# One layer of a hybrid SSD and attention encoder in float32: the 256 tokens in four pieces ahead of the weights, the key and value chunks in a row, and three places for high halves

## The chip, the cores and the metric

The kernel runs on one Trainium2 chip, launched on 8 cores. The odd cores leave at once (their span is 7 us); cores 0, 2, 4 and 6 each compute 64 of the 256 tokens. The metric is the device time in microseconds of the slowest core; lower is better.

## The reference

One layer (DEPTH 1) on 256 tokens of 2048 features, everything in float32:

```python
proj = x @ w_in
z, xbc, dt, q, k, v, ga, gb = jnp.split(proj, IN_SPLITS, axis=-1)
xbc = jax.nn.silu(causal_depthwise_conv(xbc, conv_w, conv_b))
xs, bm, cm = jnp.split(xbc, ...)                     # 4096, 8 x 128, 8 x 128
dt = jax.nn.softplus(dt + dt_bias); a = -jnp.exp(a_log)
y = ssd_chunked(xs per head, dt, a, bm, cm) + d_skip * xs   # 64 heads, 8 groups
y = y * silu(z); y = y * rsqrt(mean(y*y per group) + eps) * ssd_norm_w
y_att = sliding_window_sink_attention(q, k, v, sinks)       # 32 query, 8 key heads
merged = sigmoid(ga) * (y @ w_pa) + sigmoid(gb) * (y_att @ w_pb)
h = merged @ w_o
x = layer_norm(ALPHA * x + h)
x = layer_norm(ALPHA * x + swiglu(x))                       # hidden 5632
```

## The kernel before

Each active core owns 64 tokens and works on a window of 256 that ends with them: the window's earlier tokens are needed for the state, the convolution and the keys. All weights, some 350 MB, are read by every core, once.

**Chunks.** The weights come in 343 chunks of 2048 columns by 128 partitions (1.049 MB), a few narrower. There are four kinds. A *light* (`wide`) chunk multiplies the core's own 64 tokens (stationary, `x_own` in the first part) with two rows of tiles: 8 matmuls of 128x64 by 128x512 at line 589. A *heavy tall* chunk computes 128 features of `xbc` for all 256 tokens, split in a high and a low half of the float32 mantissa: ScalarE writes the high part of the weights into `w_hi` (line 804), VectorE the low part over the ring (line 1087), and TensorE does 16 pairs of matmuls, 512 and 256 columns (lines 626 and 628). The *one-pass tall* chunk (f = 1 of each group) is not split (line 646, 16 matmuls that the trace lists as 32). The `dt` chunk (1152 columns) is split like a tall one and is multiplied at lines 626 and 628 too, the eight *kv* chunks are split and take 12 matmuls each (lines 673 to 675). x itself is split into `x_hl` (lines 794 and 1078).

**Halves.** Every split is done in two halves of 1024 columns (`dt`: 576). `w_hi` has two places, one for each half, so that the high part of half m of a chunk can be written only when half m of the split chunk before it has been used (`wait_half_free`). The low part goes to its own place in the ring.

**Order.** `schedule()` writes one list of steps that every engine walks through in order: 6 light chunks, x_split, dt_split, dt, kv_split 0, dt_sum; then for each n of 8: kv n, the split of the next one (after the last: of tall 0,0), and one light chunk; the turn of the keys; then for eight groups g and six f: tall (g, f), the split of a following one, the convolution, further steps of the mixer (step_sizes, decay, scores, q_turn and so on), and light chunks, LIGHTS[g] of them in a group. What is left of the light ones (gates' and output projections, the feed-forward net) follows. After f = 0 the split that follows is that of (g, 2), and it stands behind the convolution and the other steps.

**Loads.** `load_plan` joins chunks to loads of at most 4096 columns (2.097 MB) and lays them in a ring of 10 chunks. A load waits until the chunks that lay in its place have been used (`chunk_used`, counted by TensorE). The first six and every even load are issued on SP's queue, the others on GpSimd's. SP first issues `pack` (constants and small parameters, 434.5 KB), then the whole x window (2048 KB), then the loads. VectorE copies the own tokens and three before them out of the window into `x_own`.

Of the kernel before, what the change touches and what calls it, by code (L numbers as in the profile page):

```python
# [7 lines left out]
F32 = mybir.dt.float32  # L8
# [5 lines left out]
P = 128  # L14
# [63 lines left out]
PART_K = 2 * KT // PARTS  # L78
FIRST_LIGHTS = 6
LIGHTS = [13, 13, 13, 13, 12, 12, 11, 11]  # L80

# [35 lines left out]
def schedule():  # L117
# [128 lines left out]
def load_plan(chunk_steps):  # L246
# [30 lines left out]
def hybrid_trunk(nc, a, out):  # L277
# [6 lines left out]
    with ExitStack() as ctx:  # L284
# [20 lines left out]
        x_raw = sbuf("x_raw", 2, KT // 2, SEQ, at=window_place)  # L305
        x_tm = sbuf("x_tm", 2, 2, GROUP_W)
# [79 lines left out]
        consts_landed, params_landed = sem("consts_landed"), sem("params_landed")  # L386
        x_landed, x_own_ready = sem("x_landed"), sem("x_own_ready")
        x_hi_done, x_lo_done = sem("x_hi_done"), sem("x_lo_done")
# [146 lines left out]
        def _(pe):  # L535
# [24 lines left out]
            def wide_chunk(c, w, k):  # L560
                last = k == WIDE_CHUNKS[w] - 1
                if w == W_Q and k == 0:
                    pe.wait_ge(x_own_ready, 1)
                if k == 0 and w >= 2 and w not in (W_O, W_O + 1, W_DOWN, W_DOWN + 1):
# [45 lines left out]
            def split_half(m, *chunk):  # L610

                done = 2 * split_index[chunk] + m + 1
                pe.wait_ge(hi_done, done)
                pe.wait_ge(lo_done, done)
                cols = half_columns(chunk[0], m)
                return w_hi[:, m, :], lo_of(chunk_of[chunk])[:, cols]
# [35 lines left out]
            for kind, c, t, details in steps:  # L652
                if kind == "dt":

                    pe.wait_ge(x_hi_done, 2)
                    pe.wait_ge(x_lo_done, 2)
                    split_products(y_ps, SSD_HEADS, "dt")
# [127 lines left out]
        def _(act):  # L785
            A = nc.scalar.activation

            act.wait_ge(consts_landed, 16)
            A(exp_alog[:], a_log, ACT.Exp).then_inc(alog_exp, 1)
            for kind, c, t, details in steps:  # L790
                if kind == "x_split":
                    for n in range(2):
                        act.wait_ge(x_landed, 16)
                        A(x_hl[:, KT // 2 * n:KT // 2 * (n + 1), 0, :], x_raw[:, n], ACT.Copy).then_inc(x_hi_done, 1)
                elif kind in ("dt_split", "kv_split", "tall_split"):
                    chunk = (kind.removesuffix("_split"),) + details
                    weights, index = weights_of(chunk_of[chunk]), split_index[chunk]
                    wait_landed(act, places[chunk_of[chunk]][0])
                    if index == 0:
                        act.wait_ge(x_lo_done, 2)  # L800
                    for m in range(2):
                        wait_half_free(act, index, m)
                        cols = half_columns(chunk[0], m)
                        A(w_hi[:, m, 0:cols.stop - cols.start], weights[:, cols], ACT.Copy).then_inc(hi_done, 1)  # L804
# [105 lines left out]
        def _(dve):  # L910
# [124 lines left out]

            dve.wait_ge(consts_landed, 16)
            dve.wait_ge(x_landed, 16)
            V.tensor_copy(x_own[:], x_raw[:].rearrange("p n k t -> p (n k) t")[:, :, SEQ - OWN - REACH:SEQ]).then_inc(x_own_ready, 1)
            for kind, c, t, details in steps:
                if kind == "dt_sum":  # L1040
                    dve.wait_ge(dt_low, 1)
                    V.tensor_tensor(proj[0:SSD_HEADS], y_ps[0:SSD_HEADS, 0:SEQ], low[0:SSD_HEADS, 0, :], ALU.add
                                    ).then_inc(dt_summed, 1)
                elif kind == "step_sizes":
                    step_sizes(turn_of["dt_turn",])
                elif kind == "decay_sums":
# [27 lines left out]
                elif kind == "x_split":  # L1074
                    for n in range(2):
                        dve.wait_ge(x_hi_done, n + 1)
                        x = x_hl[:, KT // 2 * n:KT // 2 * (n + 1)]
                        V.tensor_tensor(x[:, :, 1, :], x_raw[:, n], x[:, :, 0, :].bitcast(F32), ALU.subtract
                                        ).then_inc(x_lo_done, 1)
                elif kind in ("dt_split", "kv_split", "tall_split"):  # L1080
                    chunk = (kind.removesuffix("_split"),) + details
                    weights, index = weights_of(chunk_of[chunk]), split_index[chunk]
                    for m in range(2):
                        dve.wait_ge(hi_done, 2 * index + m + 1)
                        cols = half_columns(chunk[0], m)
                        n = cols.stop - cols.start
                        V.tensor_tensor(lo_of(chunk_of[chunk])[:, cols], weights[:, cols], w_hi[:, m, 0:n].bitcast(F32), ALU.subtract  # L1087
                                        ).then_inc(lo_done, 1)
                elif kind == "decay":
# [208 lines left out]
```

## Time and profile before

| | us |
|---|---|
| time, median of 3 runs | 981.26 (974.53 to 983.56) |
| the profiled execution: time | 975.63 |
| its spans, cores 0, 2, 4, 6 | 969.3, 972.0, 973.9, 967.8 |
| core 4: TensorE busy | 858.1 (88%) |
| core 4: VectorE, ScalarE busy | 328.4, 233.0 |
| core 4: bytes moved by DMA | 354.57 MB, mean 364 GB/s |
| core 4: the chain that ended last | TensorE 61%, DMA 33%, VectorE 3% |

The profiled execution is read on its slowest core, core 4. A share of busy time is a mean over stages that have different limits; which engine is the limit has to be read stage by stage, from the slices and windows of the span. The view of issues to landing tells how long a load took from the moment its queue issued it until it had landed, the wait behind earlier loads of the queue included.

### The profile page before, as it was taken

To read this page: it belongs to the slowest core of one execution; us is meant where nothing else is said; L and a number is where in the kernel's file an instruction comes from. 1 tells how busy PE (TensorE), PEld (TensorE's weight loads), DVE (VectorE), ACT (ScalarE), POOL (GpSimd) and SP (SyncE) were. 2 spreads that over 40 slices of the span, in tenths; PEclk is the share of its full clock that TensorE was granted. 3 is DMA by queue.
4 is the path that set the end of the run, shared out by engine and by line. 5 is a ranking of instruction groups with operands and counts; after the bars stand their busy time and mean duration, and the time that the engine had idled before them with its cause. 6 is when DMAs were issued, how large, how long until landed. Compare 5 with 4: busy or idle time off the path is not lost.

```text
span 973.9 us, 10642 instructions; the slowest of 8 cores (6.7 to 973.9 us)
## 1 busy us (share of the span) xinstructions
PE 858.1 (88%) x4520; PEld 451.9 (46%) x4520; DVE 328.4 (34%) x524; ACT 233.0 (24%) x332; POOL 46.4 (5%) x97
## 2 busy tenths in 40 slices
PE   3898999999999899999999998879777777777776
PEld 1455666665666576666666643322222222332222
DVE  2355645646647248555574621010000000000001
ACT  2344423534444325442342410001000000000000
POOL 1000000000000000000000000000000000000000
PEclk9999999999999979999999999979999999999998
DMA  8999798887797858888878899999999999999994
GB/s 359 424 428 413 286 340 343 329 333 294 306 366 282 324 192 332 307 341 313 321 296 335 332 397 430 426 404 426 429 427 428 430 427 427 427 428 429 427 428 179
DMA packets 25183, 354.57 MB, mean 364 GB/s; under 512 B 2800, under 2 KB 2800, under 8 KB 3504
## 3 DMA queue, kind: packets, MB, share of 16 engines
q1 hardware_dynamic: 13392, 186.38, 47.1%
q0 software_dynamic: 11744, 167.52, 42.9%
q8 instruction: 36, 0.59, 0.2%
q14 instruction: 11, 0.09, 0.0%
HBM read 353.36 MB, written 0.52 MB: 363 GB/s over the span
## 4 chain that ended last, share of the span: by engine, by line
PE 61%; DMA 33%; DVE 3%; issue 1%; ACT 1%; SPq 0%; DVEq 0%
DMA ring_sb<-weights 33%; PE wide_ps L589 28%; PE tall_ps L626 15%; PE tall_ps L628 7%; PE tall_ps L646 3%; PE turn_ps L548 1%; PE y_ps L727 1%; PE tall_ps L673 1%; PE tall_ps L674 1%; PE turn_ps L701 1%; PE tall_ps L675 1%; DVE w_lo_sb L1087 1%; ACT w_hi_sb L804 0%; PE turn_ps L745 0%; PE y_ps L626 0%
## 5 line engine op out<-in xcount | busy, mean ns | idle before, releaser
L626 PE MATMUL tall_ps<-x_hl_sb,w_hi_sb 128*128 128x512 f32 x640 | 232.8, 406 | 4.1 <-DVE w_lo_sb L1087 3.9
L589 PE MATMUL wide_ps<-ring_sb,x_t_sb 128*64 128x512 f32 (+1 forms) x768 | 163.2, 569 | 43.8 <-DMA ring_sb<-weights 41.9
L628 PE MATMUL tall_ps<-x_hl_sb,w_lo_sb 128*128 128x256 f32 x640 | 180.3, 282 | 0.0
L1087 DVE TENSOR_TENSOR w_lo_sb<-ring_sb,w_hi_sb 128x1024 fp32r<-128x1024 f32 (+1 forms) x98 | 117.6, 1214 | 178.0 <-ACT w_hi_sb L804 177.5
L589 PE MATMUL wide_ps<-ring_sb,x_own_sb 128*64 128x512 f32 x640 | 148.7, 606 | 18.0 <-DMA ring_sb<-weights 18.0
L626 PEld LDWEIGHTS tall_ps<-x_hl_sb,w_hi_sb 128*128 128x128 f32 x640 | 121.0, 189 | 64.1 <-issue 35.3
L804 ACT ACTIVATE w_hi_sb<-ring_sb 128x1024 fp32r<-128x1024 f32 (+1 forms) x98 | 100.9, 1047 | 117.0 <-PE tall_ps L628 63.2
L589 PEld LDWEIGHTS wide_ps<-ring_sb,x_t_sb 128*64 128x64 f32 x768 | 52.0, 138 | 151.2 <-DMA ring_sb<-weights 73.9
L628 PEld LDWEIGHTS tall_ps<-x_hl_sb,w_lo_sb 128*128 128x128 f32 x640 | 121.6, 190 | 0.0
L589 PE MATMUL wide_ps<-ring_sb,hidden_t_sb 128*64 128x512 f32 (+2 forms) x368 | 81.7, 592 | 22.4 <-DMA ring_sb<-weights 22.4
L589 PEld LDWEIGHTS wide_ps<-ring_sb,x_own_sb 128*64 128x64 f32 x640 | 42.9, 138 | 98.9 <-issue 94.3
L481 POOL DMA_DIRECT2D ring_sb<-weights x82 | 43.5, 530 | 899.4 <-PE wide_ps L589 674.0
L1162 DVE TENSOR_TENSOR hidden_sb<-gate_h_sb,wide_ps 128x512 f32<-128x512 f32 (+1 forms) x6 | 3.9, 642 | 207.3 <-PE wide_ps L589 207.3
L980 DVE SCALAR_TENSOR_TENSOR conv_sb<-proj_sb,pack_sb,conv_sb 128x255 f32<-128x255 f32 (+1 forms) x144 | 64.8, 450 | 5.1
L589 PE MATMUL wide_ps<-ring_sb,y_t_sb 128*64 128x512 f32 x256 | 59.6, 611 | 4.7 <-DMA ring_sb<-weights 4.0
L589 PEld LDWEIGHTS wide_ps<-ring_sb,hidden_t_sb 128*64 128x64 f32 x368 | 25.3, 140 | 78.3 <-issue 41.6
L1014 DVE BATCH_NORM_STATS2 quad_tuples_sb<-wide_ps 128x6 f32<-128x512 f32 x4 | 2.8, 698 | 143.3 <-PE wide_ps L589 143.3
L646 PEld LDWEIGHTS tall_ps<-x_own_sb,ring_sb 128*128 128x128 f32 x256 | 32.4, 209 | 9.8 <-issue 9.8
L646 PE MATMUL tall_ps<-x_own_sb,ring_sb 128*128 128x67 f32 x256 | 33.6, 295 | 3.3 <-DMA ring_sb<-weights 3.3
L589 PE MATMUL wide_ps<-ring_sb,merged_t_sb 128*64 128x512 f32 x128 | 31.0, 617 | 6.0 <-DMA ring_sb<-weights 5.3
L589 PEld LDWEIGHTS wide_ps<-ring_sb,y_t_sb 128*64 128x64 f32 x256 | 17.6, 139 | 39.2 <-issue 32.3
L887 ACT ACTIVATE hidden_t_sb<-turn_ps 128x512 f32<-128x512 f32 (+1 forms) x6 | 3.4, 561 | 131.4 <-PE turn_ps L548 131.4
(165 smaller groups left out, 520.9 us busy)
## 6 DMA issues: line engine op xcount, KB each, us to landing
ring_sb<-weights SPq DMA_DIRECT2D x85, 2048.0 KB, 17.9
ring_sb<-weights POOLq DMA_DIRECT2D x79, 2048.0 KB, 16.3
x_raw_sb<-x_win SPq DMA_DIRECT2D x1, 2048.0 KB, 8.3
ln_par_sb<-ln_rows SPq DMA_DIRECT2D x1, 2048.0 KB, 17.3
ring_sb<-weights SPq DMA_DIRECT2D x1, 1600.0 KB, 25.0
ring_sb<-weights SPq DMA_DIRECT2D x1, 1024.0 KB, 19.3
ring_sb<-weights POOLq DMA_DIRECT2D x1, 1024.0 KB, 17.7
ring_sb<-weights POOLq DMA_DIRECT2D x1, 512.0 KB, 13.7
```

The source lines that it names most:

```text
L481: eng.dma_start(ring[:, at:at + width], src).then_inc(landing(n), 16)
L548: mm = pe.transpose(turn(t)[:, P * n:P * n + P], tile, ident[:])
L589: mm = pe.matmul(wide(w)[OWN * j:OWN * j + OWN, first:first + n], stationary(w, PER * k + i), weights[:, at:at + n], start=k == 0 and i == ...
L626: pe.matmul(bank, hi[:, cols], x.rearrange("p o t -> p (o t)"), start=m == 0 and k == 0, stop=False, skip_group_check=True)
L628: mm = pe.matmul(bank[:, 0:SEQ], lo[:, cols], x[:, 0, :], start=False, stop=m == 1 and k == KT // 2 - 1, skip_group_check=True)
L646: mm = pe.matmul(bank[:, 0:REACH + OWN], weights[:, P * k:P * k + P], x_own[:, k, :], start=k == 0, stop=k == KT - 1)
L673: pe.matmul(tall_ps[:, n, :], x[:, 0, :], hi[:, cols], start=k == 0, stop=False)
L674: pe.matmul(tall_ps[:, n, :], x[:, 0, :], lo[:, cols], start=False, stop=False)
L675: mm = pe.matmul(tall_ps[:, n, :], x[:, 1, :], hi[:, cols], start=False, stop=k == KT - 1)
L804: A(w_hi[:, m, 0:cols.stop - cols.start], weights[:, cols], ACT.Copy).then_inc(hi_done, 1)
L980: ins = V.scalar_tensor_tensor(acc, u, taps[tap], acc, ALU.mult, ALU.add)
L1087: V.tensor_tensor(lo_of(chunk_of[chunk])[:, cols], weights[:, cols], w_hi[:, m, 0:n].bitcast(F32), ALU.subtract).then_inc(lo_done, 1)
```

## The change

- The x window comes in four pieces of 512 KB (`PIECES`), each with its own semaphore: two ahead of the first load, two behind it. `pack` is issued behind load 3.
- `x_own` is loaded from an input of its own (549 KB, behind load 4) and no longer copied by VectorE.
- The steps begin with x_split 0, x_split 1, dt_half 0, x_split 2, x_split 3, dt_half 1, dt; the matmuls of `dt` wait for two pieces in each half. The six light chunks ahead of them and the eight among the kv chunks are gone; LIGHTS has them in the eight groups, 112 in all where there were 98.
- The loads of dt, kv 0 and kv 1 hold one chunk each (`lone`), so the first loads are dt; kv 0; kv 1; kv 2 and 3; kv 4 and 5; kv 6 and 7; tall (0,0) and a light chunk.
- `w_hi` has three places (`HALVES`), used in turn: a half waits for the half three before it.
- ScalarE's exponential of a_log is done in the step step_sizes rather than first of all.

```diff
-FIRST_LIGHTS = 6
-LIGHTS = [13, 13, 13, 13, 12, 12, 11, 11]
+PIECES = 4
+HALVES = 3
+LIGHTS = [16, 14, 14, 14, 14, 14, 13, 13]
...
-    lights(FIRST_LIGHTS)
-    add("x_split")
-    add("dt_split")
+    for m in range(2):
+        add("x_split", 2 * m)
+        add("x_split", 2 * m + 1)
+        add("dt_half", m)
     add("dt", chunk=True)
     add("kv_split", 0)
     add("dt_sum")
...
-        lights(1)
     add("k_turn", turns=1)
...
-    lone = set(range(total - len(LAST_COLS) - 1, total))
+    lone = {0, 1, 2} | set(range(total - len(LAST_COLS) - 1, total))
...
-        w_hi = sbuf("w_hi", 2, HALF, dtype=F32R)
+        w_hi = sbuf("w_hi", HALVES, HALF, dtype=F32R)
...
         def wait_half_free(eng, index, m):
 
-            if index and m == 0:
-                eng.wait_ge(half_used, index)
-            elif index:
-                wait_chunk(eng, split_chunks[index - 1][1])
+            used = 2 * index + m - HALVES
+            if used >= 0 and used % 2 == 0:
+                eng.wait_ge(half_used, used // 2 + 1)
+            elif used >= 0:
+                wait_chunk(eng, split_chunks[used // 2][1])
+
+        def high(index, m):
+            return w_hi[:, (2 * index + m) % HALVES, :]
...
-            sp_eng.dma_start(pack[:], a["pack"]).then_inc(consts_landed, 16)
-            sp_eng.dma_start(x_raw[:].rearrange("p n k t -> p (n k t)"), a["x_win"]).then_inc(x_landed, 16)
+            def window_piece(n):
+                cols = KT // PIECES * SEQ
+                sp_eng.dma_start(x_raw[:, n].rearrange("p k t -> p (k t)"), a["x_win"][:, cols * n:cols * (n + 1)]
+                                 ).then_inc(x_landed[n], 16)
+
+            window_piece(0)
+            window_piece(1)
...
                 if not by_pool(n):
                     begin_load(sp_eng, n)
+                if n == 0:
+                    window_piece(2)
+                    window_piece(3)
+                if n == 3:
+                    sp_eng.dma_start(pack[:], a["pack"]).then_inc(consts_landed, 16)
+                if n == 4:
+                    sp_eng.dma_start(x_own[:].rearrange("p k t -> p (k t)"), a["x_own"]).then_inc(x_own_ready, 16)
...
                 for m in range(2):
+                    if chunk[0] == "dt":
+                        pe.wait_ge(x_hi_done, PIECES // 2 * (m + 1))
+                        pe.wait_ge(x_lo_done, PIECES // 2 * (m + 1))
                     hi, lo = split_half(m, *chunk)
...
-            act.wait_ge(consts_landed, 16)
-            A(exp_alog[:], a_log, ACT.Exp).then_inc(alog_exp, 1)
...
                 elif kind == "step_sizes":
+                    act.wait_ge(consts_landed, 16)
+                    A(exp_alog[:], a_log, ACT.Exp).then_inc(alog_exp, 1)
                     act.wait_ge(sp_arg, 1)
...
-            dve.wait_ge(x_landed, 16)
-            V.tensor_copy(x_own[:], x_raw[:].rearrange("p n k t -> p (n k) t")[:, :, SEQ - OWN - REACH:SEQ]).then_inc(x_own_ready, 1)
```

## Rows read from the trace of the kernel before

**Rows 1.** The page's 40 slices of 24.3 us: DMA in tenths, and GB/s.
```profile
DMA  8999798887797858888878899999999999999994
GB/s 359 424 428 413 286 340 343 329 333 294 306 366 282 324 192 332 307 341 313 321 296 335 332 397 430 426 404 426 429 427 428 430 427 427 427 428 429 427 428 179
```

**Rows 2.** Windows: length, busy PE, PEld, DVE, ACT, POOL, then clock, DMA share, GB/s.
```profile
50.00:60.00 10.00, 10.00 (x44) 5.55 (x43) 4.90 (x4) 4.46 (x5) 0.53 (x1) 1.00 1.01 434
...
151.90:212.50 60.60, 60.60 (x333) 39.07 (x331) 34.77 (x57) 24.66 (x38) 2.64 (x5) 1.00 0.85 329
...
320.00:340.00 20.00, 17.07 (x89) 9.33 (x87) 6.85 (x12) 7.74 (x13) 1.06 (x2) 1.00 0.83 301
340.00:360.00 20.00, 17.87 (x137) 14.69 (x138) 7.36 (x14) 4.27 (x6) 0.00 (x0) 0.74 0.53 197
```

**Rows 3.** Source line 481, one load of SP and one of GpSimd: issue, then landing.
```profile
L481 SPq DMA_DIRECT2D ring_sb<-weights x1: 327/327/327, 22.1 to 22.1; - x1
DMA to landing us min/median/max: 22.5/22.5/22.5
...
L481 POOL DMA_DIRECT2D ring_sb<-weights x1: 712/712/712, 30.0 to 30.0; - x1
...
DMA to landing us min/median/max: 14.8/14.8/14.8
```

**Rows 4.** Groups by line: the two halves of a split, busy and mean ns.
```profile
L1087 DVE TENSOR_TENSOR w_lo_sb<-ring_sb,w_hi_sb 128x1024 fp32r<-128x1024 f32 (+1 forms) x98 | 117.6, 1214 | 178.0 <-ACT w_hi_sb L804 177.5
L804 ACT ACTIVATE w_hi_sb<-ring_sb 128x1024 fp32r<-128x1024 f32 (+1 forms) x98 | 100.9, 1047 | 117.0 <-PE tall_ps L628 63.2 <-DMA ring_sb<-weights 31.6 <-PE tall_ps L675 16.8
```

**Rows 5.** Timeline of TensorE and ScalarE, 56 to 100 us: start, us, what, idle before.
```profile
56.14 1.94 PE L589 MATMUL wide_ps<-ring_sb,x_own_sb 128*64 128x512 f32 x8
58.01 0.50 PE L673 MATMUL tall_ps<-w_hi_sb,x_hl_sb 128*128 128x512 f32 x1
...
61.00 1.94 PE L589 MATMUL wide_ps<-ring_sb,x_own_sb 128*64 128x512 f32 x8
...
75.66 0.60 ACT L813 ACTIVATE k_tm_sb<-tall_ps 128x512 f32<-128x512 f32 x1 [3.80 <-PE tall_ps L675]
...
79.10 0.47 PE L626 MATMUL tall_ps<-x_hl_sb,w_hi_sb 128*128 128x512 f32 x1 [1.02 <-DVE w_lo_sb L1087]
...
84.91 3.65 PE L589 MATMUL wide_ps<-ring_sb,x_own_sb 128*64 128x512 f32 x16
...
97.68 0.47 PE L626 MATMUL tall_ps<-x_hl_sb,w_hi_sb 128*128 128x512 f32 x1 [1.81 <-DVE w_lo_sb L1087]
...
99.85 0.63 PE L626 MATMUL tall_ps<-x_hl_sb,w_hi_sb 128*128 128x512 f32 x1
```

**Rows 6.** The chain that ended last, in order of time: start, us, what.
```profile
4.82 24.96 DMA ring_sb<-weights
...
148.34 3.58 PE wide_ps L589 x16
151.92 3.72 PE tall_ps L646 x32
...
342.13 7.06 PE tall_ps L646 x32
```

**Rows 7.** Timeline of the first 21 us.
```profile
11.27 3.71 ACT L794 ACTIVATE x_hl_sb<-x_raw_sb 128x2048 fp32r<-128x2048 f32 x2 [4.64 <-DMA x_raw_sb<-x_win]
...
13.22 4.49 DVE L1078 TENSOR_TENSOR x_hl_sb<-x_raw_sb,x_hl_sb 128x2048 fp32r<-128x2048 f32 x2 [1.15 <-ACT x_hl_sb L794]
...
16.29 1.97 PE L589 MATMUL wide_ps<-ring_sb,x_own_sb 128*64 128x512 f32 x4 [16.29 <-DMA ring_sb<-weights]
...
20.57 0.15 PEld L589 LDWEIGHTS wide_ps<-ring_sb,x_own_sb 128*64 128x64 f32 x2 [0.58 <-issue]
```

**Rows 8.** DMA view, 160 to 180 and 300 to 320 us: issues, KB, us to landing.
```profile
ring_sb<-weights SPq DMA_DIRECT2D x2, 2048.0 KB, 9.7
...
ring_sb<-weights POOLq DMA_DIRECT2D x2, 2048.0 KB, 26.7
```

More of the change, by code:

```diff
@@ L301, in hybrid_trunk @@
         mixer_only = list(place)
[L302 removed]
+        w_hi = sbuf("w_hi", HALVES, HALF, dtype=F32R)
         x_hl = sbuf("x_hl", KT, 2, SEQ, dtype=F32R)
         window_place = list(place)
[L305 removed]
+        x_raw = sbuf("x_raw", PIECES, KT // PIECES, SEQ, at=window_place)
         x_tm = sbuf("x_tm", 2, 2, GROUP_W)
@@ L386, in hybrid_trunk @@
         consts_landed, params_landed = sem("consts_landed"), sem("params_landed")
-        x_landed, x_own_ready = sem("x_landed"), sem("x_own_ready")
+        x_landed, x_own_ready = [sem(f"x_landed{n}") for n in range(PIECES)], sem("x_own_ready")
         x_hi_done, x_lo_done = sem("x_hi_done"), sem("x_lo_done")
@@ L562, in wide_chunk @@
                 if w == W_Q and k == 0:
-                    pe.wait_ge(x_own_ready, 1)
+                    pe.wait_ge(x_own_ready, 16)
                 if k == 0 and w >= 2 and w not in (W_O, W_O + 1, W_DOWN, W_DOWN + 1):
@@ L615, in split_half @@
                 cols = half_columns(chunk[0], m)
-                return w_hi[:, m, :], lo_of(chunk_of[chunk])[:, cols]
+                return high(split_index[chunk], m), lo_of(chunk_of[chunk])[:, cols]
             def split_products(bank, step, *chunk):
                 for m in range(2):
+                    if chunk[0] == "dt":
+                        pe.wait_ge(x_hi_done, PIECES // 2 * (m + 1))
+                        pe.wait_ge(x_lo_done, PIECES // 2 * (m + 1))
                     hi, lo = split_half(m, *chunk)
@@ L786, in _, with split_high @@
             A = nc.scalar.activation
-            act.wait_ge(consts_landed, 16)
-            A(exp_alog[:], a_log, ACT.Exp).then_inc(alog_exp, 1)
+            def split_high(chunk, m):
+                weights, index = weights_of(chunk_of[chunk]), split_index[chunk]
+                wait_landed(act, places[chunk_of[chunk]][0])
+                wait_half_free(act, index, m)
+                cols = half_columns(chunk[0], m)
+                A(high(index, m)[:, 0:cols.stop - cols.start], weights[:, cols], ACT.Copy).then_inc(hi_done, 1)
             for kind, c, t, details in steps:
                 if kind == "x_split":
[L792 to L800, printed above, removed]
+                    n = details[0]
+                    act.wait_ge(x_landed[n], 16)
+                    A(x_hl[:, KT // PIECES * n:KT // PIECES * (n + 1), 0, :], x_raw[:, n], ACT.Copy).then_inc(x_hi_done, 1)
+                elif kind == "dt_half":
+                    split_high(("dt",), details[0])
+                elif kind in ("kv_split", "tall_split"):
                     for m in range(2):
-                        wait_half_free(act, index, m)
-                        cols = half_columns(chunk[0], m)
-                        A(w_hi[:, m, 0:cols.stop - cols.start], weights[:, cols], ACT.Copy).then_inc(hi_done, 1)
+                        split_high((kind.removesuffix("_split"),) + details, m)
                 elif kind == "dt_sum":
@@ L1034, in layer_norm, with split_low @@
                                            ).then_inc(ln_out, 1)
-            dve.wait_ge(consts_landed, 16)
-            dve.wait_ge(x_landed, 16)
-            V.tensor_copy(x_own[:], x_raw[:].rearrange("p n k t -> p (n k) t")[:, :, SEQ - OWN - REACH:SEQ]).then_inc(x_own_ready, 1)
+            def split_low(chunk, m):
+                weights, index = weights_of(chunk_of[chunk]), split_index[chunk]
+                dve.wait_ge(hi_done, 2 * index + m + 1)
+                cols = half_columns(chunk[0], m)
+                V.tensor_tensor(lo_of(chunk_of[chunk])[:, cols], weights[:, cols],
+                                high(index, m)[:, 0:cols.stop - cols.start].bitcast(F32), ALU.subtract).then_inc(lo_done, 1)
             for kind, c, t, details in steps:
@@ L1044, in _ @@
                 elif kind == "step_sizes":
+                    dve.wait_ge(consts_landed, 16)
                     step_sizes(turn_of["dt_turn",])
@@ L1074, in _ @@
                 elif kind == "x_split":
[L1075 to L1082, printed above, removed]
-                    for m in range(2):
[L1084 to L1088, printed above, removed]
+                    n = details[0]
+                    dve.wait_ge(x_hi_done, n + 1)
+                    x = x_hl[:, KT // PIECES * n:KT // PIECES * (n + 1)]
+                    V.tensor_tensor(x[:, :, 1, :], x_raw[:, n], x[:, :, 0, :].bitcast(F32), ALU.subtract
+                                    ).then_inc(x_lo_done, 1)
+                elif kind == "dt_half":
+                    split_low(("dt",), details[0])
+                elif kind in ("kv_split", "tall_split"):
+                    for m in range(2):
+                        split_low((kind.removesuffix("_split"),) + details, m)
                 elif kind == "decay":
@@ L1285 @@
             "x_win": window.reshape(P, -1),
+            "x_own": np.ascontiguousarray(window[:, :, SEQ - OWN - REACH:]).reshape(P, -1),
             "pack": np.concatenate([constants(core), feat, np.repeat(sinks, OWN, axis=0)] + vectors + [keys], axis=1),
```

2 lines of the change are left out of this document (removed).

## The prediction

> **What bounds the kernel now.** I read the slices of the page first [rows 1]. The reader is to see two regimes. In the first four slices (to about 97 us) and from slice 24 on (about 570 us) the DMA engines are busy all the time at 424 to 430 GB/s: there the weights' arrival sets the time. Between them they move about 325 GB/s and are 80 to 88% busy. The windows [rows 2] say what fills that middle: in 151.9 to 212.5 TensorE is busy for every microsecond, at full clock. So the middle is bound by TensorE, the last 400 us by the DMA. At the passage from one to the other the ring is full, and the rest of the weights then takes a fixed time. Hence the rule for this change: the end moves by what TensorE's last tall chunk moves, and that moves only by TensorE's idle and slow time ahead of it. The count of chunks up to there is the same: 6 + 8 + 98 light ones before, 0 + 0 + 112 after.
>
> Next I read the first 100 us. Times are from the start of the span.
>
> **Prices of the pieces.** Loads queued from the start land one after another without a gap: the load issued at 4.8 us lands 25.0 later, at 29.8 [rows 6]. By then pack (0.445 MB), x (2.097), three loads of 2.097 and one of 1.638 had moved, 10.47 MB, so landing = 5.4 us + MB / 0.429. A light chunk is 1.79 us of TensorE (two are 3.58) and 1.049 MB, 2.44 us of DMA; a kv chunk is 2.9 to 3.0 us (58.01 to 61.00, where the next light one starts; the pair's period is 61.00 - 56.14 = 4.86); a heavy tall chunk 5.8 (79.10 to 84.91), the one-pass tall chunk 3.72 [rows 5, 6]. The split of one half costs 1.05 us on ScalarE, then 1.22 us on VectorE for 1024 columns [rows 4].
>
> **What the start is now.** x lands as one piece at 11.3, and x_own has to be copied from it; TensorE's first matmul is at 16.29, and its first four take 1.97 us where eight take 1.94 later: the 1.2 GHz level, after it had done nothing, and until 20.57 by the gaps between its weight loads (0.58 us in front of that one, half of it later) [rows 5, 7]. Six light chunks at 4.9 us a pair keep it waiting on the DMA, the dt chunk waits until 29.8 and then for the split of its first half (576 columns, 0.6 us on ScalarE and 0.7 on VectorE by the rates above), about 31.4; and a kv chunk and a light chunk take 4.86 us together, against 4.89 us for their bytes. The tall chunk (0,0) begins at 79.10 [rows 5].
>
> **The start after, step by step.** Landings by the formula: piece 0 at 6.6, piece 1 at 7.9, dt (0.590 MB) 9.2, pieces 2 and 3 at 10.4 and 11.7, kv 0 14.1, kv 1 16.6, kv 2-3 21.4, pack 22.5, kv 4-5 27.4, x_own (0.549 MB) 28.6, kv 6-7 33.5. The two splits of x of 2048 columns took 3.71 us on ScalarE and 4.49 on VectorE [rows 7], so a quarter costs 1.0 and 1.2. ScalarE: piece 0 6.6 to 7.7, piece 1 to 8.9, first dt half 9.2 to 9.9; VectorE ends its low half at about 10.9. TensorE begins dt at 11.0 instead of 16.3. Its first half (8 pairs, 5.8 / 16 = 0.36 us a pair at full clock) at half clock for the same 4.3 us ends at 16.0, and the second half, split by 14.8, at 18.9. Then eight kv chunks at 2.9 us. VectorE needs 2 x 1.25 = 2.5 us for each, the DMA 2.44: both are shorter. With two places the next split could begin only when the half two before it was used: 1.05 + 1.22 + semaphores, 2.5 us, against 1.45 us of matmuls of the half between; that is a stall of a microsecond a half, which the light chunks cover today. With three places it has 2.9 us, and the stall is gone. Load kv 6-7 lands at 33.5, is split by 36.0, and is wanted at 18.9 + 6 x 2.9 = 36.3: just in time. The kv chunks end at 42.1.
>
> From the last kv chunk to the first tall one today's chain is ScalarE's two copies (k_tm at 75.66), then the split, then 79.10: 3.5 us, of which a light chunk and the key transposes cover all but 1.0 [rows 5]. Afterwards only the transposes (0.66 us) lie in it: tall (0,0) begins at **45.6**.
>
> Saved there: 79.1 - 45.6 = 33.5 us, less the 14 light chunks that TensorE still has to do later, 14 x 1.79 = 25.1: **8.4 us**.
>
> **The tall stretch.** From the end of tall (0,0), 84.91, to tall (0,2), 97.68, the chain is convolution, the step sizes (some twenty short VectorE operations) and the split; TensorE has two light chunks, the one-pass tall chunk and two more, 10.96 us, and stands idle for 1.81 [rows 5]. LIGHTS of 16 puts 2 + 3 light chunks there; the third covers the gap, and the moved exponential of a_log (0.26 us on ScalarE) fits in it. **1.8 us.** One more light chunk a group makes group 1 62.4 us long with 20 chunks, 20.97 MB: 336 GB/s, against 329 before [rows 2]; group 0 has 22 chunks in about 66 us, 350 GB/s. Both are below the 434 GB/s that the DMA gave beside the same splits in 50 to 60 [rows 2], so the ring, empty at 45, fills by some 60 us: the load for the third light chunk is wanted at 59.1 and lands by 53. The query chunks are finished exactly when the group's 16 are, and q_turn comes a 5.8 us tall chunk later: hidden. w_lo, splits and copies are the same in number: nothing. The third place also lets ScalarE split ahead instead of waiting for TensorE in the middle of each tall chunk; TensorE doesn't wait there (60.60 of 60.60), so nothing. x_own adds 0.55 MB, 1.3 us of DMA, counted above in the landings. The copy to x_own goes, 0.7 us of VectorE. The semaphore waits per half, four x transfers in place of one and ScalarE's first table load at the start lie beside waiting: nothing, with the bound below.
>
> **Sum.** 8.4 + 1.8 = 10.2 us. The profiled execution has a span of 973.9 in a time of 975.6; after: 963.7 and 965.4. That execution is 0.6% under the median of the three runs, 981.3; the same step from there gives **971** us, and this I predict.
>
> **Bounds.** Below: if the SP queue's kv 6-7 shares the engines with GpSimd's first load. That is issued when kv 3 is used, at 30.5. Today the GpSimd load of 30.0 landed at 44.8 and the SP load of 22.1 at 44.6, 2 x 2.1 MB in the 9.8 us since 35: each had half of the DMA from some 5 us after the issue on [rows 3]. At 34.5 kv 6-7 has landed; were GpSimd's load served at once, kv 6-7 would land at 36.0 and everything behind it 2.2 us later. To it comes 1.5 to 3.3 us for the clock (next part). Saving then 10.2 - 2.2 - 3.3 = 4.7, and 3 with the fixed costs of more transfers. Above: no half clock after the start's gap and none at 99 (five pairs at 0.64 for 0.36 us, worth 1.4 today) and a few waits of tall chunks less: 13 us.
>
> **Rivals.** (a) *TensorE's clock falls in the new gap.* After the last kv chunk it stands idle for about 2.9 us. Today, after waits of some 3 us in 320 to 340, the next one-pass tall chunk took 7.06 us instead of 3.72 [rows 6], the 1.2 GHz level, and the window around it has a granted clock of 0.74 [rows 2]; after the 1.8 us wait at 97.68 some matmuls took 0.63 instead of 0.40 us [rows 5]. Against it: the 1.0 us wait at 79.10 was followed by full speed. Price 3.3 us, saving 6.9, time 974 (the rivals' times are counted from 981.3); 17%. The Trainium skill, "TensorE: Matmul & The Clock Gate", Part 1, has the throttled state as the default, which activity releases; the slow start of [rows 7] agrees.
>
> (b) *The start's transfers share or queue worse than the formula.* Each 512 KB piece or lone load with a gap of half a microsecond behind it, and GpSimd's load served at once: 9 x 0.5 + 2.2 = 6.7 late, of which 1 to 2 are absorbed by the splits: saving 5, time 976; 10%. For it speaks only that such small transfers are not in the trace; against it the gapless landings. The Trainium skill, "DMA: Bandwidth & Descriptors", section "Queues, rings and completion order", says that each engine goes round robin between the queues with work, packet by packet; the pair that landed at 44.6 and 44.8 agrees with it.
>
> (c) *The DMA becomes the bound in the tall stretch; slower.* A load lands 8 to 10 us after its issue in 160 to 180, but 26.7 us in 300 to 320 [rows 8], and in 320 to 340 TensorE was busy for only 17.07 of 20 us and then lost 3.3 more by its clock [rows 2, 6]. Such lags are caught up with what the DMA has over the demand, 429 - 329 = 100 GB/s today, 93 after. If this were not so harmless and two such lags a core cost 8 us more each, 16 in all, the saving of 10 turns into a loss of 6: 987. It decides from 5 us more a lag. Chance 7%: a reserve that falls by 7% should not double a wait.
>
> (d) *Nothing moves*: the light chunks covered what they cost, and the eight kv chunks in a row stall a microsecond each on VectorE (2.5 of 2.9 us is close). 8 us lost, time 979; 10%.
>
> **Chances.** The forecast, a saving of 7 to 13 us, 56%; rivals as given. 1%, or 9.8 us, is about what a measurement of this kernel can tell from no change. The forecast's middle lies just above it: three fifths of its 56% are 0.34, and the spread of the measurement (the three runs differ by 9 us) lifts a third of the 27% of (a) and (b) over it, 0.08: faster 0.42; same 0.51; slower 0.07. The range: 13 us under 975.6 is 962.6; a saving of 3 from 981.3 is 978.3; so 962 to 979.
>
> **What would show it.** Right: first matmul at 11 (not 16), first kv matmul near 19, tall (0,0) near 45.6, TensorE busy without a gap between kv chunks, no wait ahead of tall (0,2), DMA slices below full from about 70 us rather than 100, and the last tall chunk about 10 us earlier. Wrong: kv matmuls that wait for w_lo or the DMA (b, d), matmuls at twice their length in tall (0,0) or (0,1) (a), waits of tall chunks on w_lo with landings over 20 us in several groups (c). The forecast falls altogether if TensorE is earlier at the last tall chunk and the end doesn't follow.

## The result, and the profile after

| | before | after |
|---|---|---|
| time, median of 4 runs each, us | 981.43 (974.53 to 983.56) | 971.7 (967.96 to 972.89) |
| ratio, with 95% interval | | 0.9873 (0.9833 to 0.9914) |
| profiled execution: time | 975.63 | 971.63 |
| spans, cores 0, 2, 4, 6 | 969.3, 972.0, 973.9, 967.8 | 969.9, 958.4, 956.2, 961.1 |

The kernel is 1.3% faster, 9.7 us in the medians. The spans show at once that the profiled executions are not a like pair: core 0 is the slowest one after and did not gain, the other three gained 7 to 18 us. That difference between the cores has to be explained too.

The slices of the page after, core 0, 24.2 us each: TensorE's granted clock, DMA in tenths, GB/s.

```profile
PEclk9999999999999999999999998979999999999999
DMA  8999698889769878889889899999999999999994
GB/s 347 429 394 334 243 359 312 345 311 320 294 262 343 341 301 339 341 343 361 305 332 363 320 397 428 428 429 426 428 426 429 428 428 428 426 428 428 428 429 194
```

Against [rows 1] the first full stretch of DMA is shorter: slices 2 and 3 (48 to 97 us) have 394 and 334 GB/s where 428 and 413 stood. On core 4, which no lag disturbs there, the DMA is full to about 78 us (405 GB/s in 70 to 80, 346 in 80 to 90); the prediction had the ring full by some 60 us and the slices below full from about 70. From there on TensorE is the bound. The last full stretch begins again about slice 24.

The start, timeline of TensorE on core 0 and on core 4: start, us, what, idle before and what ended it.

```profile
10.88 0.76 PE L646 MATMUL y_ps<-x_hl_sb,w_hi_sb 128*128 128x512 f32 x1 [10.88 <-DVE w_lo_sb L1060]
...
42.83 0.66 PE L565 MATMUL turn_ps<-ident_sb,k_tm_sb 128*128 128x128 f32 x4 [0.69 <-ACT k_tm_sb L833]
45.61 0.48 PE L646 MATMUL tall_ps<-x_hl_sb,w_hi_sb 128*128 128x512 f32 x1 [2.13 <-DVE w_lo_sb L1060]
```
```profile
27.80 0.40 PE L691 MATMUL tall_ps<-w_hi_sb,x_hl_sb 128*128 128x512 f32 x1
...
30.56 0.44 PE L691 MATMUL tall_ps<-w_hi_sb,x_hl_sb 128*128 128x512 f32 x1
...
45.46 0.47 PE L646 MATMUL tall_ps<-x_hl_sb,w_hi_sb 128*128 128x512 f32 x1 [2.12 <-DVE w_lo_sb L1060]
51.18 3.65 PE L606 MATMUL wide_ps<-ring_sb,x_own_sb 128*64 128x512 f32 x16
54.76 3.79 PE L666 MATMUL tall_ps<-x_own_sb,ring_sb 128*128 128x67 f32 x32
58.48 5.37 PE L606 MATMUL wide_ps<-ring_sb,x_own_sb 128*64 128x512 f32 x24
63.95 0.47 PE L646 MATMUL tall_ps<-x_hl_sb,w_hi_sb 128*128 128x512 f32 x1
```

TensorE begins at 10.9 (forecast 11.0) and the first tall chunk at 45.6 on core 0 and 45.5 on core 4 (45.6). A kv chunk takes 30.56 - 27.80 = 2.76 us in a row without a wait. Tall (0,2) begins at 63.95 without a wait, where [rows 5] had 97.68 after one of 1.81. Between the two lie 97.68 - 63.95 = 33.7 us; before, 18 light chunks had been done by then, after, 5, so 13 x 1.79 = 23.3 us of light work were still owed: **10.4 us gained** on core 4, against 10.2 in the sum.

What core 0 then lost. Windows of core 0 after (columns as in [rows 2]), the DMA view of cores 0 and 4 for 60 to 80 us (issues, KB, us to landing), and TensorE's waits on core 0 in the whole span:

```profile
53.00:90.00 37.00, 35.28 (x192) 20.58 (x192) 20.09 (x45) 12.77 (x17) 1.58 (x3) 1.00 0.98 363
90.00:97.00 7.00, 1.43 (x5) 1.01 (x4) 2.45 (x3) 3.52 (x4) 0.53 (x1) 0.77 0.96 330
97.00:103.00 6.00, 6.00 (x26) 5.10 (x26) 5.45 (x9) 0.72 (x3) 0.00 (x0) 0.70 0.22 93
```
```profile
ring_sb<-weights SPq DMA_DIRECT2D x2, 2048.0 KB, 28.2
...
ring_sb<-weights SPq DMA_DIRECT2D x1, 2048.0 KB, 9.4
```
```profile
PE tall_ps L646 <- DVE w_lo_sb L1060: 14.1, 4, 5.6
```

On core 0 loads issued from 60 us on landed after 28 us, on core 4 after 9 to 11. In 90 to 97 TensorE was busy for 1.4 of 7 us, and its clock was low behind it (0.70). The slice view of 98.5 to 103 us shows what the loads were waiting for; 40 slices of 0.11 us:

```profile
DMA  3000333003000003000030000300000300003000
GB/s 146 0 0 0 146 146 146 0 0 146 0 0 0 0 0 146 0 0 0 0 146 0 0 0 0 146 0 0 0 0 0 146 0 0 0 0 146 0 0 0
DMA packets 13, 0.16 MB, mean 36 GB/s; under 512 B 3, under 2 KB 3, under 8 KB 3
```

36 GB/s and single packets, most of them some 0.5 us apart: a sixteenth of 429 GB/s is 27. So, by this estimate, all but about one of the 16 engines have finished and stand idle; the last one is behind, by the landings (28 us instead of 9 to 11) some 17 us, and a load counts as landed only when its part has. The view doesn't name the engine. This is the lag of [rows 8], and loads that land late in the same way are met in the tall part of every kernel looked at below.

### The profile page after: what moved, and what is told of

Same layout as the page of the kernel before. It is cut to its first block, busy times and chain, and to the rows that moved or that the text cites. A ratio compares the mean times of both kernels' runs of the same rounds, so it can differ in the third digit from the quotient of the medians.

```text
span 969.9 us, 10698 instructions; the slowest of 8 cores (6.9 to 969.9 us)
## 1 busy us (share of the span) xinstructions
PE 862.5 (89%) x4520; PEld 459.6 (47%) x4520; DVE 329.1 (34%) x525; ACT 234.6 (24%) x335; POOL 46.4 (5%) x97
## 4 chain that ended last, share of the span: by engine, by line
PE 62%; DMA 35%; DVE 1%; issue 1%; SPq 1%; ACT 1%; DVEq 0%
DMA ring_sb<-weights 35%; PE wide_ps L606 32%; PE tall_ps L646 15%; PE tall_ps L648 7%; PE tall_ps L666 3%; PE turn_ps L565 1%; PE y_ps L745 1%; PE turn_ps L719 1%; DVE w_lo_sb L1060 1%; ACT w_hi_sb L811 0%; PE turn_ps L763 0%; PE turn_ps L726 0%; PE turn_ps L777 0%; SPq L486 0%; PE tall_ps L691 0%
## 5 line engine op out<-in xcount | busy, mean ns | idle before, releaser
L646 PE MATMUL tall_ps<-x_hl_sb,w_hi_sb 128*128 128x512 f32 x640 | 237.7, 412 | 14.2 <-DVE w_lo_sb L1060 14.1
L606 PE MATMUL wide_ps<-ring_sb,x_t_sb 128*64 128x512 f32 (+1 forms) x768 | 168.6, 593 | 38.8 <-DMA ring_sb<-weights 37.4
L648 PE MATMUL tall_ps<-x_hl_sb,w_lo_sb 128*128 128x256 f32 x640 | 182.5, 285 | 0.0
L646 PEld LDWEIGHTS tall_ps<-x_hl_sb,w_hi_sb 128*128 128x128 f32 x640 | 123.5, 193 | 75.1 <-issue 45.4
L606 PE MATMUL wide_ps<-ring_sb,x_own_sb 128*64 128x512 f32 x640 | 144.8, 597 | 1.6 <-DMA ring_sb<-weights 1.6
L606 PEld LDWEIGHTS wide_ps<-ring_sb,x_t_sb 128*64 128x64 f32 x768 | 56.1, 144 | 147.7 <-issue 86.7
L648 PEld LDWEIGHTS tall_ps<-x_hl_sb,w_lo_sb 128*128 128x128 f32 x640 | 124.1, 194 | 0.0
L811 ACT ACTIVATE w_hi_sb<-ring_sb 128x1024 fp32r<-128x1024 f32 (+1 forms) x98 | 100.0, 1045 | 81.6 <-DMA ring_sb<-weights 45.9
L606 PE MATMUL wide_ps<-ring_sb,hidden_t_sb 128*64 128x512 f32 (+2 forms) x368 | 84.2, 608 | 19.7 <-DMA ring_sb<-weights 19.3
L987 DVE TENSOR_TENSOR proj_sb<-tall_ps,low_sb 128x256 f32<-128x256 f32 x40 | 16.9, 423 | 83.9 <-ACT low_sb L841 83.9
L841 ACT ACTIVATE low_sb<-tall_ps 128x256 f32<-128x256 f32 x40 | 15.2, 379 | 89.5 <-PE tall_ps L648 89.5
L855 ACT ACT_TABLE_LOAD x19 | 24.4, 1283 | 45.7 <-DVE conv_sb L1000 45.6
## 6 DMA issues: line engine op xcount, KB each, us to landing
ring_sb<-weights POOLq DMA_DIRECT2D x1, 1024.0 KB, 15.6
```

The source lines that it names most:

```text
L606: mm = pe.matmul(wide(w)[OWN * j:OWN * j + OWN, first:first + n], stationary(w, PER * k + i), weights[:, at:at + n], start=k == 0 and i == ...
L646: pe.matmul(bank, hi[:, cols], x.rearrange("p o t -> p (o t)"), start=m == 0 and k == 0, stop=False, skip_group_check=True)
L648: mm = pe.matmul(bank[:, 0:SEQ], lo[:, cols], x[:, 0, :], start=False, stop=m == 1 and k == KT // 2 - 1, skip_group_check=True)
L811: A(high(index, m)[:, 0:cols.stop - cols.start], weights[:, cols], ACT.Copy).then_inc(hi_done, 1)
L841: A(low[:, n % 2, :], tall_ps[:, n % 2, SEQ:], ACT.Copy).then_inc(low_copied, 1)
L855: A(dst, conv[:, n % 2, 0:size], ACT.Silu).then_inc(conv_act, 1)
```

## The experiments

Each kernel below was timed on one chip together with the kernel before, and the spans of every core are there; on which chips the profile pair above ran isn't known. That bears on the question about core 0.

**The changed kernel again, on another chip.**

> The changed kernel itself, beside its parts on the same chip. Theory: every core gains about the same, 10 to 14 us, whichever core is the slowest on this chip (on the chip of the last four kernels it was core 4 by 10 us, in the kernel before too); ratio 0.985 to 0.990. Rival (the gain falls on undisturbed cores only, and a core with DMA lags gains nothing, as core 0 seemed to do in the profile after): the slowest core's median moves by less than 5 us, ratio 0.995 or more.

Ratio 0.9882 (0.9825 to 0.9938). Medians by core (0, 2, 4, 6): before 964.8, 969.3, 982.3, 971.5; after 957.8, 963.9, 971.8, 961.6. So every core gains, 7.0, 5.4, 10.5 and 9.9 us, and the slowest one, core 4 here, gains the most. The rival falls; the theory's ratio holds, but its 10 to 14 us a core do not: three of the four gained less. Which core is slowest belongs to the chip: core 4 here by 8 to 11 us over the next one, core 6 on the chip of the three later runs with one queue, core 0 (by 14) on that of the run with both queues and tall (0,0) in a load of its own, each time in the kernel before too. That core 0 gained nothing in the profile pair is then most likely the mark of two chips; this is not shown.

**Two places instead of three.**

```diff
-HALVES = 3
+HALVES = 2
```

> The changed kernel with two places for the high halves instead of three. Theory: with two places a half of a kv chunk can only be split once the half two before it is used, 1.05 + 1.22 us and two semaphores (2.5 us) against 1.45 us of matmuls, so a kv chunk takes about 3.95 us instead of 2.8; the first tall chunk begins at 53 to 55 instead of 45.5, and the time is 5 to 8 us above the changed kernel's 971.7, so 977 to 980. Rival (the third place does nothing, all comes from the order of the loads): tall chunk at 45.5, 972.

```profile
29.81 0.47 PE L691 MATMUL tall_ps<-w_hi_sb,x_hl_sb 128*128 128x512 f32 x1 [0.72 <-DVE w_lo_sb L1060]
...
31.65 0.47 PE L691 MATMUL tall_ps<-w_hi_sb,x_hl_sb 128*128 128x512 f32 x1 [0.21 <-DVE w_lo_sb L1060]
...
34.00 0.47 PE L691 MATMUL tall_ps<-w_hi_sb,x_hl_sb 128*128 128x512 f32 x1 [0.73 <-DVE w_lo_sb L1060]
...
55.85 0.56 PE L646 MATMUL tall_ps<-x_hl_sb,w_hi_sb 128*128 128x512 f32 x1 [2.12 <-DVE w_lo_sb L1060]
```

The time is 983.2 (forecast 977 to 980), ratio 1.0009 (0.9967 to 1.005): the whole gain is gone. The timeline of core 4 shows why: a chunk of the row takes 34.00 - 29.81 = 4.19 us (forecast 3.95) against 2.76, the splits stand in front of every half, and tall (0,0) comes 10.4 us later, at 55.85.

**The third place alone, in the kernel before.**

```diff
-        w_hi = sbuf("w_hi", 2, HALF, dtype=F32R)
+        w_hi = sbuf("w_hi", 3, HALF, dtype=F32R)
```

and the wait for the half three before, as in the change.

> The kernel before with three places for the high halves and nothing else. Theory: between light chunks two places never stalled TensorE but for the 1 us ahead of tall (0,0), so the third place alone is worth nothing: ratio 0.998 to 1.002. Rival: the third place speeds the tall stretch up (a split no longer waits for TensorE in mid-chunk): ratio 0.990 to 0.996.

Ratio 0.9995 (0.9961 to 1.0029), tall (0,0) at 79.8 on core 4: nothing, as expected. The third place pays only with the new start and its row, and they pay only with the third place. If splits in the middle of tall chunks held TensorE up, the third place would have helped here.

**x whole ahead of dt.**

```diff
             window_piece(1)
+            window_piece(2)
+            window_piece(3)
...
-                if n == 0:
-                    window_piece(2)
-                    window_piece(3)
```

> The changed kernel with all four pieces of x issued ahead of the dt load, as if x came whole. Theory: dt lands at 11.7, its matmuls begin at 13.1 instead of 10.8; the kv chunks are bound by TensorE, so the 2.2 us stay: tall (0,0) at 47.7, ratio to before 0.2% above the changed kernel's. Rival (the stream of kv loads sets the pace, the last one landing at 33.5): tall (0,0) at 45.6 as before, no difference.

```profile
13.87 0.77 PE L645 MATMUL y_ps<-x_hl_sb,w_hi_sb 128*128 128x512 f32 x1 [13.87 <-ACT x_hl_sb L816]
...
47.24 0.64 PE L645 MATMUL tall_ps<-x_hl_sb,w_hi_sb 128*128 128x512 f32 x1 [2.13 <-DVE w_lo_sb L1059]
```

Core by core the matmuls begin 2.8 to 3.1 us later and tall (0,0) 1.7 to 2.8 us later (2.2 forecast), so the rival falls; ratio 0.9931 (0.9897 to 0.9965). The medians of cores 0, 2 and 6 are 0.9 to 1.1 us over the changed kernel's, that of core 4 is 4.7 over. The order of the pieces is worth about 2 us at the start, on the slowest core perhaps more; the intervals of the two kernels overlap.

**Light chunks among the kv chunks.** The first form had one light chunk behind each kv chunk and 13 in each group.

```diff
-LIGHTS = [16, 14, 14, 14, 14, 14, 13, 13]
+LIGHTS = [13, 13, 13, 13, 13, 13, 13, 13]
...
+        lights(1)
     add("k_turn", turns=1)
```

> The changed kernel with one light chunk behind each kv chunk again (LIGHTS 13 in every group, so the sum is the same), the x pieces and the three places kept. Theory: a kv and a light chunk are bound by their 2.1 MB, 4.89 us a pair; the last kv chunk lands at 53 and the first tall chunk begins near 62, of which 14.3 us are light work done earlier: 2.2 us worse, and the wait of 1.8 us ahead of tall (0,2) is back: 4 us over the changed kernel, 976 on cores without a DMA lag. Rival (the light chunks cost nothing where they were, the gain comes from dt first): the same as the changed kernel, 972.

My expectation overlooked x_own. It is issued behind load 4 and landed at 29; the first light chunk waited 7.3 us for it:

```profile
29.11 3.63 PE L607 MATMUL wide_ps<-ring_sb,x_own_sb 128*64 128x512 f32 x8 [7.35 <-DMA x_own_sb<-x_own]
```

The ratio is 0.9995 (0.9956 to 1.0035), but it holds that wait. The second form issues x_own behind load 1:

> As the run with one light chunk behind each kv chunk, but x_own is issued behind load 1, so that the first light chunk doesn't wait 7.4 us for it. Theory: kv and light chunks bound by their bytes, tall (0,0) at 62 with 8 light chunks (14.3 us) done: 2 us behind the changed kernel, and 2 more for the wait ahead of tall (0,2); ratio to before 0.990 to 0.993. Rival (light chunks among kv chunks are what costs the most): ratio as in the first form of this run, 0.998 to 1.002.

Ratio 0.9927 (0.9884 to 0.9971). The ratio lies in the forecast range, but the path does not: tall (0,0) begins at 68.7 on core 4, not at 62; less 14.3 us of light work that is 9 us behind the changed kernel instead of 2. The stretch is bound by its bytes (the DMA moves 426 to 434 GB/s from 15 to 65 us), and from 30.6 us on GpSimd's loads share the engines with it, which I had left out. On core 4 a kv chunk's matmul at 44.91 came after a wait of 3.69 us for its split, and the granted clock of 45 to 55 is 0.70. The wait ahead of tall (0,2) is back as well, 1.8 us on cores 0, 2 and 4. By core it is 10.6, 6.1, 6.5 and 3.4 us over the changed kernel. So taking the light chunks out of the row is worth some 3 to 10 us by core; the intervals of the two ratios overlap.

**The chain ahead of tall (0,0).** The change leaves 2.8 us idle there (0.69 and 2.12 above). First with its split moved ahead of kv 7 in the steps:

```diff
     for n in range(KT // 2):
+        if n == KT // 2 - 1:
+            add("tall_split", 0, 0)
         add("kv", n, chunk=True)
         if n < KT // 2 - 1:
             add("kv_split", n + 1)
-        else:
-            add("tall_split", 0, 0)
```

> The changed kernel with the split of tall (0,0) ahead of kv 7 in the order of steps, so that ScalarE splits it before it copies the keys and values. Theory: the chain from the last kv chunk to the first tall one loses the splits (2.3 us); tall (0,0) begins at 43.5 instead of 45.5 and the cores without a DMA lag end 2 us earlier; the slowest core may hide it, so 968 to 972. Rival: the load of tall (0,0) lands only at 43, and the split then holds the copies up: tall (0,0) at 46 or later, 972 or more.

The rival's mechanism was right: ScalarE waited 3.31 us for the load, which landed at 42.5, and the key copies came behind the split; tall (0,0) at 45.44, as before. By core 956.8, 962.7, 973.5, 960.6: the changed kernel's times within 2 us; ratio 0.9935 (0.9903 to 0.9967). Then with a load of its own for tall (0,0) as well:

```diff
-    lone = {0, 1, 2} | set(range(total - len(LAST_COLS) - 1, total))
+    lone = {0, 1, 2, 9} | set(range(total - len(LAST_COLS) - 1, total))
```

> The changed kernel, both queues kept, with the split of tall (0,0) ahead of kv 7 in the steps and tall (0,0) in a load of its own. The early split alone moved nothing, as its load of two chunks landed at 42.5. Theory: two links end together there, landing and ScalarE's copies, and both have to go: the load of one chunk lands by 40 although it shares the engines with GpSimd's, tall (0,0) at 43.5 to 44, 2 us less than the changed kernel on every core, ratio 0.984 to 0.988. Rival (sharing with GpSimd's load holds it up all the same): tall (0,0) at 45 or later, the changed kernel's ratio.

This miss teaches the most. Tall (0,0) begins at 50.0 to 50.6 on the four cores, 4.5 us later than in the changed kernel. Source line of the loads, core 4: kv 6-7 on SP's queue and the first load of GpSimd, first in the changed kernel, then in this one (issue at; us to landing).

```profile
L486 SPq DMA_DIRECT2D ring_sb<-weights x1: 446/446/446, 8.2 to 8.2; - x1
DMA to landing us min/median/max: 25.5/25.5/25.5
...
L486 POOL DMA_DIRECT2D ring_sb<-weights x1: 715/715/715, 31.0 to 31.0; - x1
DMA to landing us min/median/max: 15.1/15.1/15.1
```
```profile
L486 SPq DMA_DIRECT2D ring_sb<-weights x1: 432/432/432, 8.3 to 8.3; - x1
DMA to landing us min/median/max: 30.7/30.7/30.7
...
L486 POOL DMA_DIRECT2D ring_sb<-weights x1: 715/715/715, 24.7 to 24.7; - x1
DMA to landing us min/median/max: 14.4/14.4/14.4
```

A load of one chunk still fits at the end of the ring, so the load behind it begins at the ring's start and may be issued as soon as kv 1 is used, at 24.7 instead of 31.0. It takes half of the engines while kv 6-7 is on its way, which lands at 39.0 instead of 33.7, and TensorE waits 5.27 us for kv 6. This is the sharing of the prediction's lower bound, which in the changed kernel just doesn't happen. Even so the ratio is 0.9872 (0.9839 to 0.9906), that of the changed kernel; why the late start doesn't show in it is open. One thing works the other way: TensorE is idle for only 0.69 us shortly ahead of tall (0,0) here, before the transposes, and tall (0,0) took 5.8 us on all four cores, its time at full clock.

**One queue.**

```diff
         def by_pool(n):
-            return n >= ALONE and n % 2 == 1
+            return False
```

> The changed kernel with every weight load on SP's queue, none on GpSimd's. In the changed kernel core 0 lost about 11 us to two stretches (from 60 and from 210 us) in which loads landed 20 to 30 us after their issue instead of 8 to 10. Theory A (a single DMA engine falls behind, whatever the queue): such stretches stay on some cores, time 966 to 976. Theory B (GpSimd's queue is what falls behind): landings stay at 8 to 10 us in the whole tall stretch on all four cores and the time falls to 955 to 960.

> The changed kernel with every load on SP's queue, timed again in more rounds. Theory: 8 us under the changed kernel on every core, ratio to before 0.979 to 0.985. Rival: the first timing, of four runs, was a lucky draw and the ratio is the changed kernel's own, 0.987 to 0.989.

965.9, ratio 0.9857 (0.9784 to 0.9931), and 964.8, ratio 0.9819 (0.9767 to 0.9871). On the chip of the changed kernel's second timing the medians by core are 949.1, 953.4, 964.1, 953.1: 8 to 11 us under it on every core. The ratios differ by less (0.9857 and 0.9819 against 0.9882), and their intervals overlap; that the second queue costs time rests on the medians by core and on the kernel before, below. Neither theory of the expectation holds as it stood. The lags stay (loads of SP land after 20 to 26 us in some stretches, on all four cores), so it isn't GpSimd's queue that falls behind; but in this profile TensorE pays much less for them. Its waits on core 4 in 80 to 545 us, changed kernel on that chip, then one queue:

```profile
PE tall_ps L646 <- DVE w_lo_sb L1060: 12.1, 3, 9.4
PE wide_ps L606 <- DMA ring_sb<-weights: 3.5, 1, 3.5
```
```profile
PE tall_ps L646 <- DVE w_lo_sb L1060: 4.9, 1, 4.9
```

Over the four cores such waits are 4.7, 11.4, 15.6 and 10.8 us with two queues, 0.2, 2.2, 4.9 and 4.0 with one: 7.8 us less in the mean. The last tall chunk comes 8.2 us earlier and the end 10.1, so 2 us more are won behind the last tall chunk, where the DMA sets the pace; what wins them is open. The second timing with one queue, on another chip, tempers this. Its waits are 0, 0, 4.2 and 11.1 us, and the slowest core, core 6, still has

```profile
PE tall_ps L646 <- DVE w_lo_sb L1060: 10.7, 4, 5.1
PE wide_ps L606 <- DMA ring_sb<-weights: 0.4, 1, 0.4
```

With one queue the slowest core of either chip is still 9 to 11 us over the next one. So that core's disadvantage did not go with the second queue.

My reading: an engine that is behind serves one queue's loads in the order in which they are wanted; with two it divides itself between a load that is wanted now and one that is wanted later. No run shows the engine's own order. A rival stands untested: these runs take away the second queue and GpSimd's way of issuing (the profile calls its queue software_dynamic, SP's hardware_dynamic) at once, and none put half of the loads on a second queue of SP's kind.

> The kernel before with every weight load on SP's queue. Theory: what one queue gives is independent of the change: a DMA engine that has fallen behind then serves the load that is wanted first instead of halving its time between two queues' loads; TensorE's waits in the tall stretch (7 to 11 us in the kernel before) fall to about 3, ratio 0.992 to 0.995. Rival (the gain came from the changed kernel's start alone, where GpSimd's first load no longer shares the engines with kv 6-7): ratio 0.998 to 1.002.

976.8, ratio 0.9941 (0.9906 to 0.9976), its medians by core 7 to 9 us under before. So one queue gains without the change too, and the rival falls. The waits fell less than forecast: 5.5, 2.4, 5.4 and 8.8 us on the four cores, 5.5 in the mean and not 3 (9.8, 11.5, 7.4 and 7.0 in the kernel before).

> The changed kernel with every load on SP's queue, the split of tall (0,0) ahead of kv 7 in the steps, and tall (0,0) in a load of its own. Theory: that load lands near 36, so both links of the chain (landing and split) are gone and only the key copies and transposes are left: tall (0,0) at 43.4 instead of 45.8, 2.3 us less than the kernel with one queue alone. Rival (the ring's new alignment, or the later landing of the light chunk behind it, gives the gain back): no difference to it.

```profile
43.04 0.66 PE L565 MATMUL turn_ps<-ident_sb,k_tm_sb 128*128 128x128 f32 x4 [0.69 <-ACT k_tm_sb L833]
...
43.45 0.48 PE L646 MATMUL tall_ps<-x_hl_sb,w_hi_sb 128*128 128x512 f32 x1
```

The same edits as the run that gave 50.0, but on one queue, and tall (0,0) begins right behind the transposes, at 43.45 (forecast 43.4). 958.7, ratio 0.9756 (0.9704 to 0.9807): the best kernel of the study, 2.4% under before and 1.2% under the changed one by the ratios. It is 6.1 us under the kernel with one queue alone, of which the earlier start of tall (0,0) explains 1.9 to 2.7. There is a second part. Without the 2.1 us of idle time ahead of it tall (0,0) keeps the full clock: it took 5.8 us on all four cores, against 7.3 on three of the four with one queue alone. Core 4 with one queue alone, then here; the second line of each is where tall (0,0) has ended:

```profile
46.12 0.47 PE L646 MATMUL tall_ps<-x_hl_sb,w_hi_sb 128*128 128x512 f32 x1 [2.12 <-DVE w_lo_sb L1060]
53.41 3.65 PE L606 MATMUL wide_ps<-ring_sb,x_own_sb 128*64 128x512 f32 x16
```
```profile
49.27 3.65 PE L606 MATMUL wide_ps<-ring_sb,x_own_sb 128*64 128x512 f32 x16
```

So tall (0,0) ends 2.1 to 4.2 us earlier, 3.4 in the mean; the rest is not explained, and the runs of each kernel differ by 6 to 8 us.

## Why the prediction was right, and where it was not

- **Time**: 971 forecast, 971.7 measured; 10.2 us of gain forecast, 9.7 in the medians. The nearness of these two is partly luck: by core the gain was 5.4 to 10.5 us on one chip, and below stand two terms of several us that the sum doesn't have.
- **Start**: first matmul 11.0, measured 10.9; kv 6-7 landed at 33.7 (33.5); tall (0,0) at 45.6, measured 45.4 to 45.9 in the profile. The formula from gapless landings held for pieces of 0.5 MB; rival (b), half a microsecond per transfer, did not occur. The Trainium skill, "DMA: Bandwidth & Descriptors", section "Anatomy of one DMA — SWDGE (gpsimd) path", puts about 2 us of fixed cost on one DMA of GpSimd's path, most of it completion. On SP's queue kv 6-7, its twelfth transfer, landed 0.2 us behind a formula without any cost per transfer, so among transfers queued one behind the other no such cost adds up here.
- **kv row**: first kv matmul at 19.0 on core 4 (18.9); 2.9 us a chunk forecast, 2.76 measured with three places; 4.19 with two (3.95 in that run's expectation). Rival (d) falls with the same rows.
- **Wait ahead of tall (0,2)**: gone, 1.8 us as forecast, and back in the run with 13 light chunks a group.
- **Clock, rival (a)**: it came on about half of the cores, 0 and 2 here, 2 and 4 in the second profile of the changed kernel; the sum has nothing for it. On core 0 the window 45 to 53 has a granted clock of 0.79, and tall (0,0) took 7.3 us (45.61 to 52.9) instead of 5.7 on core 4 (45.46 to 51.18): 1.6 us, half of the 3.3 put on it. With one queue it came on seven of eight cores, and cost up to 2.8.
- **DMA in the tall stretch, rival (c)**: the lags are there, and they are dear: 90 to 103 us on core 0 alone cost some 8 us. But they were as dear before: TensorE's waits in 80 to 545 us are 7.0 to 11.5 us a core in the kernel before and 4.3 to 13.6 in the profile after, 8.9 and 8.1 in the mean, so they drop out of the difference. The step that failed is smaller: I took such lags for something that the DMA's reserve absorbs, with TensorE's waits at nothing beyond the start. They are 4 to 16 us a core in the changed kernel's two profiles, and 7.8 of the second one's 10.6 in the mean went with a change of queue.
- **The rule**, that the end follows the last tall chunk: it held, less one chunk. The last matmul of the last tall chunk begins 2.2, 17.0, 18.4 and 11.2 us earlier on cores 0, 2, 4 and 6 of the profile pair, 12.2 in the mean (564.0 to 547.0 on core 2), and their ends come 9.3 us earlier in the mean. From that matmul to the end it is 408 to 411 us on every core before and 411 to 414 after. The prediction counts the same chunks up to there in both kernels; but of the last group's light chunks three stand behind its last tall chunk where two stood, and a chunk is 2.44 us of DMA, which the 2.9 us between the two means fit. In the profile after, the cores differ by 14 us in when this last stretch begins and by 2 in how long it takes, so what makes a core slow lies ahead of the last tall chunk.
- **Not taken apart**: no run takes away the single-chunk loads of dt, kv 0 and kv 1 or the separate input for x_own, nor moves `pack` or the exponential back; their share stands on the landings and the timeline alone.

## What to carry to other kernels

Order the first transfers by what the first long chain needs, and then price the row that remains: a producer chain of latency L over units of length u needs about L/u + 1 places (here 2.5 / 1.4 + 1, some 2.8: two stalled, three did not), and until it has them, work put between the units hides a stall rather than costs time. An idle stretch between two such rows can cost twice, by itself and by the slower clock behind it. When a stream of loads is consumed in order, try it on one queue; here a second one, GpSimd's, let a later load take half of the engines from the one that was wanted, and where a load lies in the ring decided when that began. Compare cores with the same core of the same chip before a core's loss is put down to a change.

## What the runs showed of the hardware

By the slice views about one of the 16 DMA engines falls behind by some 10 to 20 us once or twice in the 500 us of the tall stretch, on every core looked at, with two queues or one; loads then land after 16 to 32 us instead of 8 to 10, until it has caught up. A tail at about a sixteenth of the bandwidth (27 GB/s) stands in every kind of kernel: 36 GB/s on core 0 after, 27 on core 4 before (350 to 356 us), 24 on core 4 of the changed kernel's second profile (413 to 422 us), 33 on core 6 with one queue (112 to 115 us). The slowest core is nearly always the same one on a chip, by 8 to 14 us over the next one; that the lags make it so is likely but not shown. The Trainium skill, "DMA: Bandwidth & Descriptors", section "Latency and other measured facts", calls engines 7 and 15 usually slower and guesses at the descriptor rings of GpSimd's path; here the lag stayed with no weight load on that path, so that guess doesn't explain it, and which engine it was no view here shows.

And the mean granted clock of the changed kernel rose from about 0.97 with two queues to 0.99 with one (from 0.98 to 0.99 in the kernel before), which I hadn't expected. Most of it lies behind 545 us, where the DMA sets the pace and a faster TensorE gains nothing: 0.94 to 0.97 there with two queues, 0.99 with one, and 0.98 to 1.00 in 40 to 545 us with either. Loads that land one by one may leave TensorE shorter waits than loads that land in pairs, but this was not tried by itself.
